# One norm merged into the stage before it, reordered hand-overs, and products added in TensorE's waits, in a two-block transformer kernel

## What was changed

`norm_to_hT` is removed. `after_experts` of the last layer now makes `hT` as in the first layer, with an RMS norm, and writes the transposes' columns in the other order of rows; it also makes the gate row. x still goes to HBM, and is read back in the other order during the next projection. In both layers the column sums (`tail.add_up`) move behind the four mixing tiles, and the transposes start tile by tile. In a hand-over, y times gate and x times scale are made before the root is there, and the root enters in one fused operation with the addition. The gate products move ahead of turn 2, with warm-up products around; others stand ahead of a norm projection's first turn. Smaller edits (where buffers are allotted, an activation's place of output, semaphores) and the body of the removed function are left out.

```diff
@@ -637,13 +637,15 @@
         act.wait_ge(self.y_out, i + 1)
         if i >= 2:
             act.wait_ge(self.half_sq, i - 1)
+        if i > NT and self.out is not None:
+            act.wait_ge(self.x_sq, t)
         self.k.nc.scalar.activation(self.junk[:, i % 2, :], self.y[:, t, n * 512:(n + 1) * 512], ACT.Square,
                                     accum_out=self.sy[:, n, t:t + 1]).then_inc(self.half_sq, 1)
     def square_tile(self, act, t):
         act.wait_ge(self.y_out, t + 1)
         if t:
-            act.wait_ge(self.half_sq, t)
+            act.wait_ge(self.x_sq if self.out is not None else self.half_sq, t)
         self.k.nc.scalar.activation(self.junk[:].rearrange("p a n -> p (a n)"), self.y[:, t, :], ACT.Square,
                                     accum_out=self.sy[:, 0, t:t + 1]).then_inc(self.half_sq, 1)
@@ -657,9 +659,9 @@
     def square_x(self, act, t):
         act.wait_ge(self.x_added, t + 1)
-        if t >= 2:
-            act.wait_ge(self.turned, t - 1)
-        self.k.nc.scalar.activation(self.xn[:, t % 2, :], self.k.x[:, t, :], ACT.Square, accum_out=self.sx[:, t:t + 1]).then_inc(self.x_sq, 1)
+        act.wait_ge(self.half_sq, (t if self.whole else NT + t) + 1)
+        self.k.nc.scalar.activation(self.junk[:].rearrange("p a n -> p (a n)"), self.k.x[:, t, :], ACT.Square,
+                                    accum_out=self.sx[:, t:t + 1]).then_inc(self.x_sq, 1)
         act.wait_ge(self.x_sq, t + 1)
         self.k.nc.scalar.activation(self.rx[:, t:t + 1], self.sx[:, t:t + 1], ACT.Sqrt, scale=1.0 / D, bias=self.eps[:]).then_inc(self.x_root, 1)
@@ -681,21 +683,29 @@
         s = self.sy[:, 0, t:t + 1]
         self.k.nc.vector.tensor_tensor(s, s, self.sy[:, 1, t:t + 1], ALU.add).then_inc(self.y_sum, 1)
+    def gated(self, dve, t, link, a, b):
+        dve.wait_ge(self.y_out, (t if self.whole else NT + t) + 1)
+        if t >= 2 and self.out is not None:
+            dve.wait_ge(self.turned, t - 1)
+        link(self.k.nc.vector.tensor_tensor(self.xn[:, t % 2, a:b], self.y[:, t, a:b], self.gate[:, a:b], ALU.mult))
+
     def residual(self, dve, t, link):
-        V, y, x = self.k.nc.vector, self.y[:, t, :], self.k.x[:, t, :]
+        V, gated, x = self.k.nc.vector, self.xn[:, t % 2, :], self.k.x[:, t, :]
         dve.wait_ge(self.y_root, t + 1)
         link(V.reciprocal(self.ry[:, t:t + 1], self.ry[:, t:t + 1]))
-        link(V.scalar_tensor_tensor(y, y, self.ry[:, t:t + 1], self.gate, ALU.mult, ALU.mult))
-        V.tensor_tensor(x, x, y, ALU.add).then_inc(self.x_added, 1)
+        V.scalar_tensor_tensor(x, gated, self.ry[:, t:t + 1], x, ALU.mult, ALU.add).then_inc(self.x_added, 1)
+
+    def scaled(self, dve, t, link):
+        dve.wait_ge(self.x_added, t + 1)
+        if t == 0:
+            dve.wait_ge(self.row_out, 2)
+        link(self.k.nc.vector.tensor_tensor(self.xn[:, t % 2, :], self.k.x[:, t, :], self.scale[:], ALU.mult))
     def modulate(self, dve, t, link):
         V, xn = self.k.nc.vector, self.xn[:, t % 2, :]
         dve.wait_ge(self.x_root, t + 1)
-        if t == 0:
-            dve.wait_ge(self.row_out, 2)
         link(V.reciprocal(self.rx[:, t:t + 1], self.rx[:, t:t + 1]))
-        link(V.scalar_tensor_tensor(xn, self.k.x[:, t, :], self.rx[:, t:t + 1], self.scale[:], ALU.mult, ALU.mult))
-        V.tensor_tensor(xn, xn, self.shift[:], ALU.add).then_inc(self.in_made, 1)
+        V.scalar_tensor_tensor(xn, xn, self.rx[:, t:t + 1], self.shift[:], ALU.mult, ALU.add).then_inc(self.in_made, 1)
     def turn(self, pe, t):
         pe.wait_ge(self.in_made, t + 1)
@@ -748,8 +758,11 @@
     part(3, 1).then_inc(hand.tile_done, 1)
     if hand.out is not None:
         hand.turn(pe, 1)
+        hand.gate_after(pe)
+        pe.wait_ge(hand.y_out, NT + 3)
+        warm_up(k, pe, 6, 12)
         hand.turn(pe, 2)
-        hand.gate_after(pe)
+        warm_up(k, pe, 6, 16)
         hand.turn(pe, 3)
@@ -809,7 +822,11 @@
             k.nc.vector.tensor_tensor(yv, yv, hand.pair(t), ALU.add).then_inc(hand.y_out, 1)
         else:
             k.nc.vector.tensor_tensor(y[:, 512:D], y[:, 512:D], k.ps[:, 4 + t, :], ALU.add).then_inc(hand.y_out, 1)
+            hand.gated(dve, t, link, 512, D)
             hand.add_halves(dve, t)
+            hand.gated(dve, t, link, 0, 512)
+            return
+        hand.gated(dve, t, link, 0, D)
     if hand.out is None:
         for t in range(NT):
@@ -822,16 +839,20 @@
     sum_of(1)
     if hand.late_rows is not None:
         hand.scale_out(dve, hand.late_rows)
+    hand.scaled(dve, 0, link)
     hand.modulate(dve, 0, link)
     hand.residual(dve, 1, link)
+    hand.scaled(dve, 1, link)
     sum_of(2)
     hand.modulate(dve, 1, link)
     hand.low(dve, 0)
     hand.residual(dve, 2, link)
+    hand.scaled(dve, 2, link)
     sum_of(3)
     hand.modulate(dve, 2, link)
     hand.low(dve, 1)
     hand.residual(dve, 3, link)
+    hand.scaled(dve, 3, link)
     hand.low(dve, 2)
     hand.modulate(dve, 3, link)
     hand.gate_to_row(dve)
@@ -1016,6 +1037,7 @@
                                        start=i == 0 and a == 0 and o == 0 and q == 0, stop=i == 1 and a == 1 and q == half - 1)
                 return mm
+            warm_up(k, pe, 0, 20)
             H.turn(pe, 0)
             for t in range(NT):
                 mm = part(t, 0)
@@ -1129,6 +1151,8 @@
             hand.turn(pe, 0)
             tile(3)
             hand.turn(pe, 1)
+            pe.wait_ge(hand.low_out, 1)
+            warm_up(k, pe, 0, 20)
             hand.turn(pe, 2)
             hand.gate_after(pe)
             hand.turn(pe, 3)
...
-
...
@@ -2849,15 +2671,17 @@
         def _(sp):
             for i in range(2):
                 sp.dma_start(gb[:, i, :], bcast(affine[i], 0, P)).then_inc(gb_landed, 16)
-            if turned:
-                tail.load(sp)
-                sp.wait_ge(mixed, NT)
-                k.load_ahead(sp, ahead)
-            sp.wait_ge(gb_landed, 32)
-            if store is not None:
-                for t in range(NT):
+            tail.load(sp)
+            if last:
+                for t in range(NT - 1):
                     sp.wait_ge(x_done, t + 1)
                     sp.dma_start(store[t], k.x[:, t, :]).then_inc(k.x_moved, 16)
+            sp.wait_ge(mixed, NT)
+            k.load_ahead(sp, ahead)
+            sp.wait_ge(gb_landed, 32)
+            if last:
+                sp.wait_ge(x_done, NT)
+                sp.dma_start(store[NT - 1], k.x[:, NT - 1, :]).then_inc(k.x_moved, 16)
         @block.gpsimd
         def _(pool):
@@ -2881,18 +2705,39 @@
                     for i in range(2):
                         mm = pe.matmul(mix(t)[:, n, :], diag[:, i, t, :], gathered(i, t)[:, 512 * n:512 * (n + 1)], start=False, stop=i == 1)
                 mm.then_inc(mixed, 1)
-                if turned and t == 1:
-                    tail.add_up(pe)
-            if turned:
-                pe.wait_ge(var_y, NT)
-                pe.wait_ge(normed_y, NT)
-                pe.wait_ge(tail.mod_done, 1)
-                for t in range(NT):
-                    pe.wait_ge(normed_x, t + 1)
-                    for q in range(KD):
-                        mm = pe.transpose(k.ps[:, q, t * P:(t + 1) * P], xn(t)[:, q * P:(q + 1) * P], k.ident[:])
-                        if t == NT - 1:
-                            mm.then_inc(t_done, 1)
+            tail.add_up(pe)
+
+            def columns(q, t):
+                return k.ps[:, q, :].rearrange("p (i r) -> p i r", r=CLS)[:, :, t] if last else k.ps[:, q, t * P:(t + 1) * P]
+
+            def transposes(t, qs):
+                for q in qs:
+                    mm = pe.transpose(columns(q, t), xn(t)[:, q * P:(q + 1) * P], k.ident[:])
+                    if t == NT - 1:
+                        mm.then_inc(t_done, 1)
+
+            pe.wait_ge(var_y, NT - 1)
+            pe.wait_ge(normed_y, NT - 1)
+            for t in range(2):
+                pe.wait_ge(normed_x, t + 1)
+                transposes(t, (0, 1, 4, 5))
+            pe.wait_ge(var_y, NT)
+            pe.wait_ge(normed_y, NT)
+            for t in range(2):
+                transposes(t, (2, 3))
+            pe.wait_ge(normed_x, 3)
+            transposes(2, range(6))
+            pe.wait_ge(tail.mod_done, 1)
+            for t in range(3):
+                transposes(t, (6, 7))
+            pe.wait_ge(normed_x, NT)
+            transposes(NT - 1, range(KD))
+            if last:
+                pe.wait_ge(low_dve, 2)
+                for j in range(KD):
+                    mm = pe.matmul(k.ps[:, j // 4, (j % 4) * P:(j % 4 + 1) * P], k.mod[:, 16 + j:17 + j].to_broadcast([P, P]), k.ident[:],
+                                   start=True, stop=True)
+                mm.then_inc(gate_made, 1)
         @block.scalar
         def _(act):
@@ -2948,11 +2798,19 @@
                     ins = V.bn_stats(st[:, r, t, n, :], mix(t)[:, n, :] if r == 0 else k.x[:, t, 512 * n:512 * (n + 1)])
                 link(ins)
```

(179 more changed lines are left out.)

6 lines of the change are left out of this document (removed).

## The program it belongs to

```python
# first block, a layer
h = _layer_norm(x) * (1.0 + sc1) + sh1
x = _layer_norm(DN_ALPHA * x + g1 * _mixer(h, ...), ln1_g[l], ln1_b[l])
h = _layer_norm(x) * (1.0 + sc2) + sh2
x = _layer_norm(DN_ALPHA * x + g2 * _moe(h, ...), ln2_g[l], ln2_b[l])

# second block, a sublayer (mixer or mlp): the kernel's form of it
h = rms(x) * gain_in * (1.0 + scale) + shift
y = sublayer(h)
x = x + gate * rms(y) * gain_out
```

## Where the time went without the edit

| | |
|---|---|
| time, median of 3 | 3378.7 us (3377.43 to 3380.02) |
| profiled execution: time, span | 3376.58 us, 3374.8 us |
| mean granted TensorE clock | 0.956 |
| TensorE products, busy | 3090.6 us (92%), 14982 instructions |
| VectorE busy | 2209.7 us (65%) |
| ScalarE busy | 1225.4 us (36%) |
| GpSimd busy | 390.0 us (12%) |
| DMA | 578.63 MB, mean 171 GB/s |

### Its profile

The page is one execution under the profiler, slowest core; times in us unless marked ns, Lnnn a source line. Parts: engine busy times, 40 slices in busy tenths (PEclk is TensorE's granted clock), DMA queues, the critical chain, the costliest instruction groups (busy, mean ns, idle before and its releaser), DMA issues. The chain is left out here.

```text
span 3374.8 us, 39239 instructions
## 1 busy us (share of the span) xinstructions
PE 3090.6 (92%) x14982; PEld 2508.7 (74%) x14982; DVE 2209.7 (65%) x3132; ACT 1225.4 (36%) x1661; POOL 390.0 (12%) x152
## 2 busy tenths in 40 slices
PE   6999989997999999998798899889999898889998
PEld 5878778775778878776586677768887786758887
DVE  7857676995766685997535565776665565564445
ACT  3344244673325324665225435321112322331112
POOL 0000001000000001000000000224442000014443
PEclk8999999998999998999799999989999898889999
DMA  8655527994843851998450052124432451113322
GB/s 304 227 197 187 204 98 269 395 407 162 296 143 129 290 176 75 374 396 315 179 181 30 26 180 82 63 87 150 149 128 72 148 190 66 57 51 100 99 99 75
DMA packets 284020, 578.63 MB, mean 171 GB/s; under 512 B 21209, under 2 KB 129425, under 8 KB 276940
## 3 DMA queue, kind: packets, MB, share of 16 engines
q1 hardware_dynamic: 272528, 535.39, 44.7%
q10 hardware_dynamic: 6716, 24.21, 1.8%
q0 software_dynamic: 4608, 16.78, 1.2%
HBM read 526.44 MB, written 76.62 MB: 179 GB/s over the span
## 5 line engine op out<-in xcount | busy, mean ns | idle before, releaser
L155 ACT CAST w_hi<-ring 128x2048 fp32r<-128x2048 f32 (+3 forms) x156 | 289.2, 1856 | 1116.7 <-PE ps L308 985.6
L308 PE MATMUL ps<-hT_hi,w_hi 128*128 128x512 f32 (+1 forms) x1256 | 493.5, 393 | 9.1 <-DVEq L3583 6.8
L308 PE MATMUL ps<-hT_lo,w_hi 128*128 128x512 f32 (+1 forms) x1256 | 491.9, 392 | 0.0
L162 POOL TENSOR_TENSOR w_lo<-ring,w_hi 128x2048 fp32r<-128x2048 f32 x64 | 306.7, 4793 | 889.0 <-ACTq L3531 514.2
L167 DVE TENSOR_TENSOR w_lo<-ring,w_hi 128x2048 fp32r<-128x2048 f32 (+3 forms) x104 | 227.1, 2187 | 191.3 <-ACT w_hi L155 190.7
L308 PE MATMUL ps<-hT_hi,w_lo 128*128 128x512 f32 (+1 forms) x1256 | 297.8, 389 | 0.0
L308 PEld LDWEIGHTS ps<-hT_hi,w_hi 128*128 128x128 f32 (+1 forms) x1256 | 237.2, 189 | 61.4 <-ACTq L3531 7.6
L308 PEld LDWEIGHTS ps<-hT_lo,w_hi 128*128 128x128 f32 (+1 forms) x1256 | 237.1, 189 | 50.1
L308 PEld LDWEIGHTS ps<-hT_hi,w_lo 128*128 128x128 f32 (+1 forms) x1256 | 234.9, 187 | 49.9 <-DVE w_lo L167 0.2
L308 PE MATMUL ps<-w_hi,hT_hi 128*128 128x512 f32 (+1 forms) x544 | 207.8, 384 | 0.0
L308 PE MATMUL ps<-w_hi,hT_lo 128*128 128x512 f32 (+1 forms) x544 | 207.0, 383 | 0.0
(11 more groups left out here) (698 smaller groups left out, 6367.7 us busy)
## 6 DMA issues: line engine op xcount, KB each, us to landing
ring<-in_mlp_w_dram SPq DMA_DIRECT2D x64, 1024.0 KB, 5.0
pieces<-in_w_ada_dram SPq DMA_DIRECT2D x96, 512.0 KB, 6.7
ring<-in_w_in_dram SPq DMA_DIRECT2D x36, 1024.0 KB, 7.2
pieces<-in_mod_w_dram SPq DMA_DIRECT2D x72, 512.0 KB, 5.0
raw_sep<-in_w_exp_down_dram SPq DMA_DIRECT2D x24, 1024.0 KB
ring<-in_e_w_in_dram SPq DMA_DIRECT2D x24, 1024.0 KB, 5.2
slots_x<-const_zeros_dram SPq DMA_DIRECT2D x2, 11776.0 KB, 45.6
raw_sep<-in_w_exp_gate_dram SPq DMA_DIRECT2D x46, 512.0 KB, 9.5
```

The source lines that it names most:

```text
L155: self.k.nc.scalar.copy(self.k.parts[0][:, i, 0:words], self.k.ring[:, i, 0:words]).then_inc(self.high, 1)
L162: self.k.nc.gpsimd.tensor_tensor(self.k.parts[1][:, i, 0:words], self.k.ring[:, i, 0:words], self.k.parts[0][:, i, 0:words].bitcast(F32), ...
L308: mm = pe.matmul(out, a if weight_left else b, b if weight_left else a, start=first and part == 0 and q == ks[0] and o == 0, stop=last and ...
```

## Expected

TensorE, busy 92% of the span, was taken as the bound, so only its waits and low-clock stretches could give time: 18 + 5 + 9 + 3 + 1 + 3 = 39 us, forecast as 37, for 3342 us; range 3327 to 3358.

## On the chip

Faster: a run takes 1.1% less time than it did.

The changed kernel takes 3338.98 us (median of 4 runs, 3332.48 to 3346.34) against 3378.06 us (4 runs, 3369.83 to 3380.02): ratio 0.9888, 95% interval 0.9872 to 0.9904, so 1.1% faster. The profiled execution took 3339.7 us, its span 3337.9 us.

The account below looks back on a forecast made before the run.

Parts of the forecast that it names:

- The joint: Last layer's mixing to the next stage, 44.9 us apart with a reload of x and a second norm: 18 us off.
- The stage after the experts of the first layer: Column sums (4.45 us) leave the middle of the mixing and fill a wait; with the low clock after them, 5 us.
- no longer ends last: Hand-overs: VectorE's chain, a 1.2 us pass shorter per tile, ends before TensorE's; turn 3 at about 2239.3 instead of 2241.8.
- The price of a warm-up product: Added products in hand-overs and norm projections: 0.34 us each, from 16 in 5.40 us.
- three hand-overs: Gate rows moved into the wait ahead of turn 2, warm-up products around: 3 us for each of three.
- The full clock behind two of the hand-overs: Products behind two of the three hand-overs run at full clock: 3 us together.
- The norm projections: 20 products ahead of a turn: 1 us late, then turn of 1.0 instead of 1.97: 1 us each, 3 in all.
- The last hand-over: The hand-over after the other three was to give 1 us.
- The slower outcome: 136 added products at half clock make turns 50 us later in sum, joint gives 9: about 3399 us; chance slower 0.02.
- the 92 us set for half clock: Slower case: 136 added products at 0.68 us each, against some 42 us of waits.

## Review

### Why the prediction was right, and where three steps missed

The forecast was 37 us less, 3342 us; the kernel took 3339.0 us, 39.1 less by the medians and 36.9 in the traces. The cause of the gain: TensorE waits less at the joint of the two blocks and in the hand-overs (its idle time fell from 284.2 to 233.3 us) and runs less at the lower clock. With the merged norm and the reordered stages after the experts alone, the kernel took 3359.3 us, 18.6 us less than before, which is about half (its interval reaches from 13 to 25 us; the two stages themselves became 18.2 us shorter). The other half is the hand-overs and norm projections: VectorE's new order (10 to 12 us, by putting the old one back) and the added products (6 to 9 us by the stages, 12 between the medians, by taking them away).

- **The joint was sized at 18 us, and the stage became 13.4 us shorter** (73.8 to 60.3). The reasoning for the part behind the mixing was right: it fell from 44.9 to 26.6 us, 18.3 less. Missed was that the stage now loads 1.5 MB of modulation sums ahead of the row gathers, while the DMA engines are full (share 0.98 to 1.04 from 1592 to 1604 us); the gathers landed in 9.2 us, and 6.2 once the sums were loaded behind the first mixed tile. With that one change the stage took 55.3 us, 18.5 us less than before; 3.3 us of the difference is the gathers' start and most of the rest the clock behind it. The trace of the kernel before had the price already: its first layer, which loads 1.0 MB of sums ahead of the gathers, began its first gathered product 12.5 us into the stage (785.39 to 797.89), the last layer, without such a load, 9.7. The Trainium skill, "DMA: Bandwidth & Descriptors", section "Issuing engines are not separate DMA queues", says that transfers started by different engines run on the same 16 DMA engines and interleave; by that rule, the trace agrees, as a load issued by SyncE delayed gathers issued by GpSimd by 3.0 us.
- **The stage after the experts of the first layer was sized at 5 us and gave 5.3**; in the other four runs with the same code there it gave 4.9 to 8.8, so the near match is partly luck. The column sums now stand in a wait, and the third tile's products follow the second's without their 4.4 us.
- **That VectorE's chain "no longer ends last" in the hand-overs, so that turn 3 follows TensorE's gate and warm-up products, was wrong.** The price of a warm-up product had been read as 0.34 us from 16 in 5.40 us at a stage's start; inside a hand-over it was 0.23 us. So the chain is shorter than forecast, turn 2 came 7.8 us after turn 1 in the first hand-over (8.7 before), and turn 3 waited for VectorE (0.67, 1.68 and 1.02 us of idle time ahead of it in the three hand-overs). Without the added products turn 3 of the first two came no earlier, 13.05 and 14.12 us behind turn 1 in both runs; with VectorE's old order put back the three hand-overs took 2.9, 4.2 and 2.6 us longer. Hence the shorter chain on VectorE counts, and three hand-overs gave 15.0 us where 9 were forecast, 12 with the clock behind them. Against the run with the merged norm and the stages after the experts alone, whose hand-overs are the old ones, they gave 11.7, so that they gave more than 12 is not shown. VectorE has no pass less: each tile has the same four passes of about 1.2 us as before, but the one with the gate now runs in the 1.55 us in which VectorE waited for ScalarE's squares, and the root enters in the pass that adds to x. A tile takes 7.69 us instead of 8.75 there.
- **The full clock behind two of the hand-overs, sized at 3 us, did not come.** The next stage's first product behind hand-over 1 still took 0.79 us, and the products stayed slow for 5.3 us, 4.4 before; behind hand-over 3 they stayed slow for 4.0 us in both kernels. From the last added product to the next stage 5.2 us pass (2219.1 to 2224.3), in which TensorE runs only turn 3. The two missed steps of the hand-overs offset each other, which is luck and not a right mechanism.
- **The norm projections were sized at 3 us and gave 3.5.** The price of 0.34 us, which made 20 products last 6.8 us and delay the turn by 1 us, was wrong here too. Twenty products last 4.7 us in two of the projections and 6.3 in the third, which starts them at the lower clock, within waits of 6.3, 8.3 and 9.3 us, so they delay nothing; the first turn takes 1.09 us instead of 1.97 and the second comes 0.9, 1.7 and 0.9 us earlier. Without the products these gains are gone (23.7 us again for the three).
- **The last hand-over was sized at 1 us and gave 1.3**; the three profiled runs in which VectorE keeps its old order were 1.3 to 2.1 us longer there than the changed kernel.
- The slower outcome, added products at half clock ahead of ready data, did not occur: behind the first hand-over's turn 1 every product ran at full clock, and TensorE had no pause before them. All 136 took about 34 us; the 92 us set for half clock rested on the same price of 0.34 us.

What stays open: the move of the gate products ahead of turn 2 was not tried alone. In the second hand-over it and the products, under the old VectorE order, gave 0.4 us together (29.5 to 29.0), in the first 1.6 to 3.3 and in the third 0 to 1.6, by which run with the old hand-overs is the base.

### What to carry to other kernels

When two stages are merged, look at what their loads now stand in front of: the time saved behind can be lost at the front, behind full DMA engines (of 18.3 us saved behind the mixing, 13.4 were left here). A stage of the same kernel that already has the merged form shows that price. In a tile-by-tile hand-over between engines, take every factor that is known early out of the chain behind the reduction, and let the late scalar enter in one fused pass. Filler products pay where TensorE would fall to the lower clock ahead of work on the chain; price them at the clock that holds inside the stage, and expect nothing behind a stage's border that they don't reach.

### What the runs showed of the hardware

The granted clock can fall while the profile shows TensorE busy without a pause. Ahead of hand-over 1 eight products, a pair of instructions each, make the rows of scale and shift, half of them with 6 rows of data. In the changed kernel all ran at full clock. In the run with only the merged norm and the stages after the experts changed, the code of this stretch being the same, the clock fell in the middle. Its windows view; the columns are the stretch, its length, busy time of the engines, clock, DMA share and GB/s:

```profile
2182.00:2187.00 5.00, 5.00 (x14) 2.04 (x13) 3.43 (x5) 1.94 (x7) 0.00 (x0) 1.00 0.81 288
2187.00:2196.00 9.00, 9.00 (x11) 2.51 (x11) 0.66 (x2) 1.33 (x4) 0.00 (x0) 0.51 0.00 0
```

0.51 is the lower of the two levels, 1.2 GHz. The stretch from the last turn of the norm projection to the first turn of the hand-over took 40.4 us there, 40.5 with VectorE's old order and 37.2 with the sums loaded later, against 34.0 in the other three profiled runs. The gate products of the third hand-over differed in the same way, behind a turn 2 at full clock (1.09 us) and the same wait of 1.95 us ahead of it: a pair took 1.12 us in the changed kernel and 2.07 with the later load. The Trainium skill, "TensorE: Matmul & The Clock Gate", section "What's actually happening", says that the chip sets the clock by how busy the array has been recently. The trace agrees for empty waits (turns of 1.94 us behind them, 1.09 behind products); why the clock fell where the profile shows 9.00 us of 9.00 busy, no run here shows. This stretch alone moved by up to 6.4 us between runs, about as large as the effect of all the added products.
